# Experts of a mixture layer in 512-column blocks, tokens gathered by DMA, the last block's turned products in two halves

**Trace summary.** One profiled execution on the slowest core, in us unless ns is written; L12 is line 12 of the kernel. 1 busy time (PEld: TensorE's weight loads), 2 busy tenths in 40 slices (PEclk: granted clock), 3 DMA queues, 4 the chain that ended last, 5 costly groups with the idle time before them and its releaser, 6 DMA issues.

```text
span 1070.9 us, 17962 instructions
## 1 busy us (share of the span) xinstructions
PE 993.8 (93%) x6758; PEld 823.3 (77%) x6759; DVE 809.8 (76%) x1111; ACT 635.7 (59%) x827; POOL 46.0 (4%) x105
## 2 busy tenths in 40 slices
PE   0786799999999999989999999999999999999995
PEld 0564477888989888767878888888888888888884
DVE  7989785444344646986678888988879888898885
ACT  4436275523342545675477767778677776867763
POOL 3003200000000001001000000000000000000000
PEclk9987799999999999999899999999999999999998
DMA  9898974767868839612369999999999999999971
GB/s 261 300 347 241 246 266 171 252 218 243 298 247 291 309 146 356 214 57 65 115 231 358 337 348 327 333 361 312 347 337 346 339 319 355 319 348 339 332 250 61
DMA packets 192086, 292.99 MB, mean 274 GB/s; under 512 B 11141, under 2 KB 157178, under 8 KB 191754
## 3 DMA queue, kind: packets, MB, share of 16 engines
q1 hardware_dynamic: 185162, 282.92, 76.4%
q10 hardware_dynamic: 4064, 5.26, 1.7%
q0 software_dynamic: 2784, 3.76, 1.7%
HBM read 287.39 MB, written 2.11 MB: 270 GB/s over the span
## 4 chain that ended last, share of the span: by engine, by line
PE 85%; DVE 9%; ACT 3%; issue 2%; DMA 1%; SPq 0%; DVEq 0%; ACTq 0%
PE ps L602 24%; PE ps L604 23%; PE ps L603 23%; PE ps L646 3%; PE ps L1070 3%; PE ps L1107 1%; PE ps L989 1%; PE ps L1096 1%; PE ps L1097 1%; DVE s_out_map L1861 1%; PE ps L691 1%; PE ps L768 1%; PE ps L779 1%; PE ps L758 1%; PE ps L1042 0%
## 5 line engine op out<-in xcount | busy, mean ns | idle before, releaser
L2223 DVE TENSOR_TENSOR w_lo<-raw,w_hi 128x2048 fp32r<-128x2048 f32 x162 | 366.2, 2288 | 64.7 <-ACT w_hi L1570 64.7
L1570 ACT ACTIVATE w_hi<-raw 128x2048 fp32r<-128x2048 f32 x162 | 303.8, 1909 | 0.0
L1654 DVE TENSOR_TENSOR w_lo<-raw,w_hi 128x2048 fp32r<-128x2048 f32 (+3 forms) x59 | 131.6, 2249 | 91.2 <-ACT w_hi L1236 90.2
L602 PE MATMUL ps<-w_hi,xe_hi 128*128 128x512 f32 x448 | 179.2, 400 | 1.3 <-DVE xe_lo L2186 1.3
L604 PE MATMUL ps<-w_hi,xe_lo 128*128 128x512 f32 x448 | 175.4, 392 | 0.0
L603 PE MATMUL ps<-w_lo,xe_hi 128*128 128x512 f32 x448 | 174.8, 390 | 0.0
L1236 ACT ACTIVATE w_hi<-raw 128x2048 fp32r<-128x2048 f32 (+3 forms) x59 | 109.0, 1875 | 70.9 <-DMA raw<-in_ffn_w_in 68.7
L602 PE MATMUL ps<-act_hi,w_hi 128*128 128x256 f32 x352 | 101.1, 287 | 1.9 <-DVE act_lo L1822 1.9
L1578 ACT ACTIVATE e_hi<-ps 128x256 fp32r<-128x256 f32 x56 | 21.5, 385 | 132.1 <-PE ps L1107 132.1
L603 PE MATMUL ps<-act_lo,w_hi 128*128 128x256 f32 x352 | 99.5, 283 | 0.0
L604 PE MATMUL ps<-act_hi,w_lo 128*128 128x256 f32 x352 | 99.5, 283 | 0.0
(11 more groups left out here) (414 smaller groups left out, 1589.5 us busy)
## 6 DMA issues: line engine op xcount, KB each, us to landing
raw<-in_moe_w_in SPq DMA_DIRECT2D x224, 512.0 KB, 5.3
raw<-in_moe_w_out SPq DMA_DIRECT2D x56, 1024.0 KB, 7.5
raw<-in_w_ada SPq DMA_DIRECT2D x48, 1024.0 KB, 9.7
raw<-in_ffn_w_in SPq DMA_DIRECT2D x44, 512.0 KB, 7.7
raw<-in_ffn_w_out SPq DMA_DIRECT2D x11, 1024.0 KB, 10.4
raw<-in_ssm_w_glu SPq DMA_DIRECT2D x16, 512.0 KB, 10.9
raw<-in_mla_w_o SPq DMA_DIRECT2D x4, 1024.0 KB, 8.8
raw<-in_mla_w_uq SPq DMA_DIRECT2D x3, 768.0 KB, 7.8
```

What stands on the lines that cost most here:

```text
L602: mm(dst, st[0], mv[0], start=first, stop=False)
L1570: af(HI[:, (V_MOE + m) % RING, :], RAW[:, (RAW_OF_W[V_MOE] + m) % RING, :], cp).then_inc(hi_done, 1)
L1654: tt_(LO[:, slot, 0:w], RAW[:, RAW_OF_W[v] % RING, 0:w], HI[:, slot, 0:w].bitcast(F32), ALU.subtract)\
L2223: tt_(LO[:, slot, :], RAW[:, (RAW_OF_W[V_MOE] + m) % RING, :], HI[:, slot, :].bitcast(F32), ALU.subtract)\
```

**Old kernel.**

| what | value |
|---|---|
| median of 3 runs | 1075.31 us (1073.29 to 1076.22) |
| profiled execution, its own time | 1072.69 us |
| profiled execution, span | 1070.9 us |
| PE busy | 993.8 us (93%) |
| PE weight loads (PEld) busy | 823.3 us (77%) |
| DVE busy | 809.8 us (76%) |
| ACT busy | 635.7 us (59%) |
| weight loads (queue q1) | 282.92 MB, 185162 packets, 76.4% of 16 engines |
| share of PE in the chain that ended last | 85% |

**Reference program.**

```python
def moe_swiglu(h, w_router, b_router, w_in, w_out):
    t = h.reshape(-1, d)                                   # 256 x 1024
    logits = (t @ w_router).astype(jnp.float32) + b_router
    top_val, top_idx = lax.top_k(logits, TOP_K)            # TOP_K = 2
    top_w = jax.nn.softmax(top_val, axis=-1)
    comb = jnp.sum(jax.nn.one_hot(top_idx, N_EXPERTS) * top_w[..., None], axis=1)
    out = jnp.zeros_like(t)
    for e in range(N_EXPERTS):                             # 8
        gu = t @ w_in[e]                                   # 1024 -> 2 * 1792
        y_e = (jax.nn.silu(gu[:, :EXPERT_DIM]) * gu[:, EXPERT_DIM:]) @ w_out[e]
        out = out + comb[:, e:e + 1] * y_e
    return out.reshape(bsz, seq, d)
```

**Change tried.** The input weights of an expert now come in seven blocks of 512 plain columns, gate columns first (three and a half blocks) and up columns after, as two units of half the depth each, one load a unit. Silu is taken from the first blocks and kept; the product, the turn and the split work on 512 columns at a time from block 3 on, the first on 256. The output weights' seven units stand behind blocks 4, 5 and 6. The turned products of the last block go to ACT and DVE in two halves of 256 columns. The tokens are stored to memory once; for the experts 1 to 7 PE forms the row numbers, DVE makes them integers, GpSimd fetches the rows with an indirect DMA, and PE turns them. The first expert is still gathered by the one-hot matmul. The scatter alternates between two banks. Some semaphores of the early stages are merged.

```diff
+BLK = 512
+EUNITS = 3 * MSTEPS
+AHEAD = 5
...
+def expert_units():
+    order, down = [], iter(range(MSTEPS))
+    for s in range(MSTEPS):
+        order += [("A", s), ("B", s)]
+        order += [("C", next(down)) for _ in range((0, 0, 0, 0, 1, 2, 4)[s])]
+    return order
...
@@ SP, the loop over expert pairs
-                    if q < 2:
-                        src = moe_in[bass.ds(i * 2 + j, 1), :, :].rearrange("o (k p) (g n) -> p (o k) g n", p=P, g=2)
-                        dst = RAW[:, slot, :].rearrange("p (k g n) -> p k g n", k=4, g=2)
-                        for g in range(2):
-                            sp.dma_start(dst[:, :, g, :], src[:, 4 * q:4 * q + 4, g, s * FB:(s + 1) * FB])\
-                                .then_inc(raw_in[slot], 16)
...
+                    else:
+                        h4 = 4 * "AB".index(kind)
+                        src = moe_in[bass.ds(i * 2 + j, 1), :, :].rearrange("o (k p) n -> p (o k) n", p=P)
+                        sp.dma_start(RAW[:, slot, :].rearrange("p (k n) -> p k n", k=4),
+                                     src[:, h4:h4 + 4, s * BLK:(s + 1) * BLK]).then_inc(raw_in[slot], 16)
@@ POOL
+            for tt in range(TT):
+                pool.wait_ge(n_tok, 3 * TT + tt + 1)
+                pool.dma_start(scr_tok[tt * P:(tt + 1) * P, :], TOK[:, tt, :]).then_inc(tok_out, 16)
+            pool.wait_ge(tok_out, 16 * TT)
+            for e in range(1, NE):
+                pool.wait_ge(idx_ok, e)
+                pool.wait_ge(g_mm, 2 * e)
+                pool.indirect_dma_start(XG[:, :], None, scr_tok[:, :],
+                                        bass.IndirectOffsetOnAxis(ap=IDX[:, 0:1], axis=0)).then_inc(xg_in, 16)
@@ PE, the gather
-            def gather(e, b, r, first=False, bank=7):
...
                 for q in range(4):
                     dt = 4 * r + q
                     for tt in range(TT):
-                        last = mm(PS[:, bank, q * P:(q + 1) * P], TOK[:, tt, dt * P:(dt + 1) * P], ONE[:, b, tt, :],
+                        last = mm(PS[:, bank, q * P:(q + 1) * P], TOK[:, tt, dt * P:(dt + 1) * P], ONE[:, 0, tt, :],
                                   start=tt == 0, stop=tt == TT - 1)
...
+            def row_index(e, b):
+                pe.wait_ge(hot_ok, e * 2 + 2)
                 for tt in range(TT):
+                    last = mm(PS[:, 2, 0:1], ONE[:, b, tt, :], ROWID[:, tt:tt + 1], start=tt == 0, stop=tt == TT - 1)
+                last.then_inc(idx_ps, 1)
+            def turn_rows(e, r, bank, first):
+                if r == 0:
+                    pe.wait_ge(xg_in, e * 16)
...
+                for q in range(4):
+                    dt = 4 * r + q
+                    last = tr(PS[:, bank, q * P:(q + 1) * P], XG[:, dt * P:(dt + 1) * P], IDENT[:, :])
+                last.then_inc(g_mm, 1)
@@ PE, the order of an expert pair
+                    for s in range(MSTEPS):
+                        if s == 0 and not start:
+                            pe.wait_ge(e_prod, e * 4)
+                        elif 2 <= s <= 5:
+                            pe.wait_ge(e_silu, e * 4 + s - 1)
+                        if s >= 5:
+                            pe.wait_ge(e_prod, e * 4 + s - 4)
+                        expert_half(i, j, s, 0)
+                        if s >= 4:
+                            products_transpose(e, s - 4)
+                        expert_half(i, j, s, 1)
+                        if 1 <= s <= 4 and not start:
+                            scatter(e - 1, s - 1)
+                        if s == 2 and not end:
+                            row_index(e + 1, 1 - j)
+                        if s == 4:
+                            slot_rows(e, j, end)
+                            expert_down(i, j, 0, start, end)
+                        if s >= 5 and not end:
+                            turn_rows(e + 1, s - 5, (7, 3)[s - 5], start)
+                        if s == 5:
+                            expert_down(i, j, 1, start, end)
+                            expert_down(i, j, 2, start, end)
+                    expert_down(i, j, 3, start, end)
+                    products_transpose(e, 3)
+                    for d in range(4, MSTEPS):
+                        expert_down(i, j, d, start, end)
@@ ACT
+            def last_products_hi(i, j, h):
+                act.wait_ge(t_ps, (i * 2 + j) * 4 + 4)
+                act.wait_ge(unit_used, moe_at(i, EUNITS * j + C_OF[3 + h]) + 1)
+                act.wait_ge(t_lo, (i * 2 + j) * 5 + 3 + h)
+                f = slice(2 * P * h, 2 * P * (h + 1))
+                af(EGH[:, :, :].rearrange("p a s -> p (a s)")[:, f], PS[:, 6, f], cp).then_inc(t_hi, 1)
```

More of the change, by code:

```diff
@@ L102, in loads_of @@
         return 2
-    m, steps = (n - V_FFN, FSTEPS) if n < V_MLA else (n - V_MOE, MSTEPS * NE)
-    return 1 if m == 3 * steps - 1 or (m >= 2 and (m + 1) % 3 == 2) else 2
+    m = n - V_FFN
+    return 1 if n >= V_MOE or m == 3 * FSTEPS - 1 or (m >= 2 and (m + 1) % 3 == 2) else 2
+def expert_units():
[4 more added lines that the diff above has]
+    return order
+E_UNITS = expert_units()
+A_OF = [E_UNITS.index(("A", s)) for s in range(MSTEPS)]
+B_OF = [E_UNITS.index(("B", s)) for s in range(MSTEPS)]
+C_OF = [E_UNITS.index(("C", s)) for s in range(MSTEPS)]
 RAW_COUNT, _slots = [], [0] * RING
@@ L203, in program @@
         C32 = at("cq_f32", [P, 5, SEQ], 176)
[L205 to L208, removed]
+        XEH = at("xe_hi", [P, DT, P], 160, F32R)
+        XEL = at("xe_lo", [P, DT, P], 164, F32R)
+        EG = at("e_gate", [P, ED], 168)
+        EPR = at("e_prod", [P, 2, FB], 175)
+        ONE = at("one_hot", [P, 2, TT, P], 177)
+        HOT = at("hot_cols", [P, 2, 2, TT], 183)
+        IDX = nc.alloc_sbuf_tensor_at("row_idx", [P, 1], U32, offset=BASE + int(183.25 * KB))
         YACC = at("y_acc", [P, TT, D], 184)
@@ L212, in program @@
         XE32 = at("xe_f32", [P, DT, P], 192)
[L213 to L216, removed]
+        XG = at("x_rows", [P, D], 196)
+        EGH = at("e_hi", [P, 4, P], 200, F32R)
+        EGL = at("e_lo", [P, 4, P], 202, F32R)
         TRI = at("tri", [P, P], 196)
@@ L227, in program @@
         VC = at("v_cols", [P, 2, TT], 170)
[L228 removed]
+        VH = at("v_one_hot", [P, 2, TT, P], 177)
+        VSI = at("v_silu", [P, 2, FB], 171)
         kc = 204
@@ L343, in step_piece, with expert_piece @@
                     src[:, 4 * half:4 * half + 4, :, s * FB:(s + 1) * FB])
+        def expert_piece(q, w_in2, w_out2):
+            kind, s = E_UNITS[q]
+            if kind == "C":
+                return step_piece("C", s, w_in2, w_out2)
+            half = "AB".index(kind)
+            return "p (k n) -> p k n", dict(k=4), \
+                w_in2.rearrange("(k p) n -> p k n", p=P)[:, 4 * half:4 * half + 4, s * BLK:(s + 1) * BLK]
         def stream_step(m, steps):
@@ L380, in moe_at @@
         def moe_at(i, m):
[L382 to L387, removed]
+            return i * (2 * EUNITS) + (V_MOE + m)
         def wait_raw_moe(eng, i, m):
@@ L440, in load @@
                     sp.dma_start(*part).then_inc(raw_in[slot], 16)
-            looped = 6 * MSTEPS - 1
-            for r, (kind, n) in enumerate(STREAM[:RAW_OF_W[V_MOE + looped]]):
+            for r, (kind, n) in enumerate(STREAM[:RAW_OF_W[V_MOE + 2 * EUNITS]]):
                 if r in (26, 27):
@@ L523, in _ @@
             link_(pool.tensor_tensor(SHIFT[:, :, GH:2 * GH], SHIFT[:, :, GH:2 * GH], blocks[:, 2, :, :], ALU.add))
-            pool.tensor_tensor(SHIFT[:, :, GH:2 * GH], SHIFT[:, :, GH:2 * GH], blocks[:, 3, :, :], ALU.add).then_inc(shift_ok, 1)
+            pool.tensor_tensor(SHIFT[:, :, GH:2 * GH], SHIFT[:, :, GH:2 * GH], blocks[:, 3, :, :], ALU.add).then_inc(const_ok, 1)
             pool.dma_start(POSI[:, :], pos_in[0, :].rearrange("(t p) -> p t", p=P),
@@ L1052, in _, with gather @@
             keep_warm(4, 2)
-            def gather(e, b, r, first=False, bank=7):
[L1058 to L1066, removed]
+            def gather(r, bank):
+                pe.wait_ge(hot_ok, 2)
                 for q in range(4):
@@ L1069, in gather, with slot_rows, scatter @@
                     for tt in range(TT):
-                        last = mm(PS[:, bank, q * P:(q + 1) * P], TOK[:, tt, dt * P:(dt + 1) * P], ONE[:, b, tt, :],
+                        last = mm(PS[:, bank, q * P:(q + 1) * P], TOK[:, tt, dt * P:(dt + 1) * P], ONE[:, 0, tt, :],
                                   start=tt == 0, stop=tt == TT - 1)
                 last.then_inc(g_mm, 1)
[L1074 to L1079, removed]
-                for tt in range(TT):
-                    tr(PS[:, 7, tt * P:(tt + 1) * P], ONE[:, b, tt, :], IDENT[:, :])
+            def row_index(e, b):
+                pe.wait_ge(hot_ok, e * 2 + 2)
+                for tt in range(TT):
+                    last = mm(PS[:, 2, 0:1], ONE[:, b, tt, :], ROWID[:, tt:tt + 1], start=tt == 0, stop=tt == TT - 1)
[3 more added lines that the diff above has]
+                    pe.wait_ge(xg_in, e * 16)
```

(217 more changed lines are left out.)

142 lines of the change are left out of this document (58 added, 84 removed).

**After the run.** Faster: a run takes 1.7% less time than it did.

The changed kernel takes 1057.38 us (median, 1055.13 to 1058.22) against 1075.37 us for the kernel before (four runs of each): a ratio of 0.9832, with a 95% interval from 0.9811 to 0.9854. It is 18 us faster, and the forecast of 1060 us with its range holds.

The account below looks back on a forecast made before the run. TensorE was taken to bound the expert stage, with DMA just keeping up. Gather (13 to 18 us) and end (about 1 us) gave 14 to 19 us, less some 2 us for waits: 1060 us predicted, between 1050 and 1076 us.

Parts of the forecast that it names:

- TensorE sets the pace of the expert stage: Expert stage, 700 to 800 us: TensorE busy all 100.00 us at full clock; VectorE has 14 us and ScalarE 27 us spare.
- The gather is worth 13 us, or up to 18 us if turns overlap: Experts 1 to 7: one-hot matmuls (3.9 us each) give way to turns (at most 1.5 us) and row numbers (0.5 us).
- the 0.19 us taken as the upper bound: Turns of fetched rows on TensorE: each takes at most 20.5/108 = 0.19 us, so eight at most 1.5 us.
- About 1 us at the end: Stage end: last turn, rounding (384 ns) and remainder (420 ns) stood before the last product; other products now cover them.
- Some 2 us for new waits: Expert stage: some 2 us taken off the gain, as VectorE and ScalarE work in order and wait for larger blocks.
- The transfers just keep up, thanks to rows of 2 KB: Expert DMA: gather adds 0.5 MB to each expert's 22 MB, some 360 GB/s; rows growing from 1 KB just keep up.
- so there is little room beside it: Expert stage DMA: a share of 0.99 at 339 GB/s was read as leaving little room for more transfers.
- the path to 1080 us: Wider rows bring nothing: 22.5 MB at 344 GB/s, 65.5 us per expert, blocks wait for weights; slower had chance 0.12.

**Why the prediction was right.**

The main cause of the 18 us is the gather that left TensorE: put alone into the kernel before, the DMA gather brought 1073.81 us down to 1058.42 us, and with only the one-hot matmul put back the changed kernel took 1071.42 us. The 512-column blocks and their order account for about 2 us of the expert stage, which in the total times cannot be told from noise.

**TensorE sets the pace of the expert stage.** Right. It was busy for 100 of 100 us before and after, and what was taken from its stream came off the time one for one: the one-hot matmuls (27.2 us) less the turned rows (8.4 us) and row numbers (3.5 us) are 15.3 us of busy time, and the stage lost 15.1 us with the DMA gather put alone into the kernel before and grew by 15.6 us with the one-hot matmuls put back into the changed one.

**The gather is worth 13 us, or up to 18 us if turns overlap.** Right: 15.3 us, in the middle. The row numbers cost 0.5 us for each expert as the similar one-column products had shown (3.5/7). The turns cost 8.4/56 = 0.15 us each and not the 0.19 us taken as the upper bound, 1.2 us for an expert in place of 1.5. So each of the seven experts saves 3.9 - 1.2 - 0.5 = 2.2 us. Read from the delay of the products and not from busy times, a turn costs 0.11 us and the one-hot matmuls 3.6 us for an expert; the saving comes out the same.

**About 1 us at the end, where the last rounding and remainder stood before the last product.** Right in kind: the kernel before had one wait of 1.09 us there, and the changed kernel has none. The stage lengths give 1.8 us for the new order with the old gather and 2.3 us with the new one; what makes up the rest beyond this wait was not separated.

**Some 2 us for new waits, because VectorE and ScalarE work in order and wait for larger blocks.** This term was mis-sized: in the changed kernel TensorE waited only at the start and the end of the stage, 0.9 and 0.4 us, and lost nothing to it. Without the term the sum was 14 to 19 us, and 18 us were measured; with it, 12 to 17 us. But the danger it pointed at is real and larger than 2 us. With the last block's turned products handed on in one piece, TensorE stood for 13.8 us in eight waits and the kernel took 1072.87 us, the whole gain lost. The two halves keep it away.

**The transfers just keep up, thanks to rows of 2 KB.** Wrong in its reason; that the transfers did keep up was luck as far as this reason goes. The step that failed is "so there is little room beside it", read from a DMA share of 0.99 at 339 GB/s, with 344 GB/s then taken as a ceiling for 1 KB rows (337 GB/s at a share of 0.98, from 600 to 700 us, would give it). With the loads cut back to 1 KB rows the changed kernel took 1056.67 us, the share read 1.04 to 1.05 at 351 to 366 GB/s, and TensorE waited for no weights. The kernel before with the DMA gather alone, its weight rows still 1 KB, moved 360 GB/s from 700 to 800 us. The 339 GB/s before were what the engines asked for, not what the transfers could give, and so the path to 1080 us was not there. The trace of the kernel before already held the sign. ScalarE, the first to read a loaded unit, was not idle before any of the 160 units that it rounded between 540 and 1040 us (records, busy us, mean ns, idle before):

```profile
L1570 ACT ACTIVATE w_hi<-raw 128x2048 fp32r<-128x2048 f32 x160 | 300.1, 1909 | 0.0
```

The Trainium skill, "Perfetto Trace Analysis", section "Identifying the Most-Contended Engine", says that occupancy misleads for DMA because there are 16 engines, and goes by the utilization of HBM, the device memory, instead. This case's trace agrees that it misleads, with a share of 1.05 and no wait behind it. The Trainium skill, "Perfetto Trace Analysis", section "DMA Optimizations", puts a significant overhead on each small transfer, below 2 KB, and advises larger ones where a kernel is bound by transfers. Here a transfer has 512 KB or 1 MB, and only the rows of the input weights in memory have 1 or 2 KB; if these rows are taken as the small pieces, the overhead shows in the share, 0.96 to 1.00 with 2 KB rows against 1.04 to 1.05 with 1 KB rows, and not in the time.

**What to carry to other kernels.**

Where one engine is busy without a break, count what leaves its own stream and what enters it, by the busy times of like instructions. Here that gave 13 us or more ahead of the change; the instructions that came in made it 15.3 us, and the stage lost 15.1 us. A DMA share near 1 beside an engine that never waits for data does not say that the transfers are full: look whether the first engine to read the loaded data is ever idle before it, or cut the rows and see. When blocks are made larger, look at the one hand-over where no other work is left to cover it, and split that one.

**What was not expected of the hardware.**

The DMA share can exceed 1 and the rate still follow demand: with 1 KB rows and the DMA gather 360 GB/s were moved at a share of 1.05, where the kernel before had shown 0.99 at 339 GB/s. A fetch of 128 scattered rows of 4 KB landed 7.1 us after its issue at the median of seven, while 348 to 370 GB/s were moved in all, and GpSimd was busy with it for 1.1 us in the mean (2.27 us the first time, 0.94 us from the third on).

Grouping four turns in place of two lowered their busy time in the rows from 21.3 to 17.5 us for 112 turns, while the delay of the products read at one place of each timeline stayed at 0.11 us for a turn.
